# Stick-breaking attention: both heads of a pair in one ScalarE pass, carry sums in alternating buffers

### What does this kernel compute?

```python
# q, k, v: (B, S, H, Dh); 128 queries at a time
z = jnp.einsum('bqhd,bkhd->bhqk', qb, kb, preferred_element_type=jnp.float32) * scale
visible = s_idx < t_idx
log_beta = jax.nn.log_sigmoid(z)
log_keep = jnp.where(visible, jax.nn.log_sigmoid(-z), 0.0)
tail = lax.cumsum(log_keep, axis=3, reverse=True) - log_keep
a = jnp.where(visible, jnp.exp(log_beta + tail), 0.0)
out = jnp.einsum('bhqk,bkhd->bqhd', a.astype(v.dtype), vb)
```

### What was edited?

A piece is now one key block and both heads of a pair. Its scores lie in two neighbouring banks of one four-bank PSUM tensor, and each of the three ScalarE passes takes [128, 2, n] in one instruction. The turns are three rather than five. In a turn TensorE's order is: scores of this piece, carry matmuls of the piece before, value matmuls of the one before that; then, as an item of its own, the triangular matmuls of the piece before; the rest of the turn, by weight six parts of eight, is a slot for dense work. There are two PSUM pairs in place of four single banks, one e buffer of two heads in place of two of one head, and two softplus buffers in place of three. The carry is no longer added in place: VectorE reads one buffer and writes the other, copies the part that a diagonal block sees first, and GpSimd's zeroing is gone; the ones matmul on a diagonal block leaves out the first 128 columns.

```diff
@@ -197,9 +196,9 @@
     def x_sb(u):
         p = SBP[u % NT]
         out = []
-        for t in range(len(p) + 4):
-            f = 512 - p[min(t, len(p) - 1)][3]
-            out += [("sa", u, t, f), ("sb", u, t, 3 * f)]
+        for t in range(len(p) + 2):
+            f = 512 - p[min(t, len(p) - 1)][2]
+            out += [("sa", u, t, f), ("sb", u, t, f), ("rest", u, t, 6 * f)]
         return out
...
-            s0, _, _, s3 = lags(i, len(ps), 4)
+            s0, s1, s2 = lags(i, len(ps), 3)
             if s0 is not None:
-                pair, hh, kb, ql = ps[s0]
+                pair, kb, ql = ps[s0]
                 sb_no[(u, s0)] = len(sb_list)
                 sb_list.append((u, s0))
-                bk.use((u, "z", s0), s0 % 4)
-                if hh == 0 and kb == 4 * T + 3:
-                    lkz_c.add((u, pair, 0))
-                    lkz_c.add((u, pair, 1))
+                bk.use((u, "z", s0), s0 % 2 * 2)
+                if kb == 4 * T + 3:
                     kv_no[(u, "s", pair)] = len(kv_end)
                     kv_end.append((u, "o", pair))
-            if s3 is not None and ps[s3][2] > 0:
-                lks_c.add((u, s3))
+            if s1 is not None:
+                bk.use((u, "c", s1), s1 % 2 * 2)
+                if ps[s1][1] > 0:
+                    lks_c.add((u, s1))
+            if s2 is not None and ps[s2][1] == 4 * T + 3:
+                bk.use((u, "o", ps[s2][0]), 4)
         elif kind == "sb":
             ps = SBP[T]
-            _, s1, s2, s3, s4 = lags(i, len(ps), 5)
...
@@ -398,10 +395,11 @@
         Qm = arena.take([128, 8, 512], BF16)
         o_sb = [arena.take([128, 4, 512], BF16) for _ in range(2)]
         o_ml = arena.take([128, 4, 512], BF16)
-        e_sb = [arena.take([128, 512], F32) for _ in range(2)]
-        sp_sb = [arena.take([128, 512], BF16) for _ in range(3)]
-        a_sb = [arena.take([128, 512], BF16) for _ in range(4)]
-        LKS = [arena.take([128, 512], BF16) for _ in range(4)]
+        e_sb = arena.take([128, 2, 512], F32)
+        sp_sb = [arena.take([128, 2, 512], BF16) for _ in range(2)]
+        a2_sb = [arena.take([128, 2, 512], BF16) for _ in range(2)]
+        a_sb = [a2_sb[i // 2][:, i % 2, :] for i in range(4)]
+        carry = [arena.take([128, 2, 512], BF16) for _ in range(2)]
         stage = arena.take([128, 8 * 512], BF16)
         kmst = stage.rearrange("p (a b) -> p a b", a=8)
         kst = stage[:, 0:4 * 512].rearrange("p (a b) -> p a b", a=4)
...
@@ -440,7 +438,10 @@
         rt1 = tmp[:, 1024:1024 + NB * 16].rearrange("p (a b) -> p a b", a=NB)
         ki = tmp[:, 1536:1536 + NB * 16].bitcast(I32).rearrange("p (a b) -> p a b", a=NB)
 
-        banks = [es.enter_context(nc.psum_tensor("pb%d" % i, [128, 512], F32)) for i in range(8)]
+        quad = es.enter_context(nc.psum_tensor("pq", [128, 4 * 512], F32))
+        banks = [quad[:, i * 512:(i + 1) * 512] for i in range(4)]
+        banks += [es.enter_context(nc.psum_tensor("pb%d" % i, [128, 512], F32)) for i in range(4, 8)]
+        twin = {i: quad[:, i * 512:(i + 2) * 512].rearrange("p (a b) -> p a b", a=2) for i in (0, 2)}
         full = [sem("full%d" % i) for i in range(8)]
         free = [sem("free%d" % i) for i in range(8)]
 
...
                     if s0 is not None:
-                        pair, hh, kb, ql = ps[s0]
+                        pair, kb, ql = ps[s0]
                         kn = kv_no[(u, "s", pair)]
-                        p = fill((u, "z", s0))
-                        if hh == 0 and kb == 4 * T + 3:
+                        fill((u, "z", s0))
+                        if u and s0 == 0:
+                            last = len(MLP[(u - 1) % NT]) - 1
...
+                        p = twin[s0 % 2 * 2]
...
-                        ins = pe.matmul(p[:, 0:512 - ql], lhsT=kslot[kn % 2][:, kb * 128:(kb + 1) * 128], rhs=Qz[u % 2][:, 2 * pair + hh, ql:512],
-                                        start=True, stop=kb < 4 * T, skip_group_check=True)
-                        if kb >= 4 * T:
...
+                        for hh in range(2):
+                            ins = pe.matmul(p[:, hh, 0:512 - ql], lhsT=kslot[kn % 2][:, kb * 128:(kb + 1) * 128], rhs=Qz[u % 2][:, 2 * pair + hh, ql:512],
+                                            start=True, stop=kb < 4 * T, skip_group_check=True)
+                            if kb >= 4 * T:
+                                ins = pe.matmul(p[:, hh, 0:128], lhsT=ident, rhs=nstrict, start=False, stop=True, skip_group_check=True)
                         ins.then_inc(full[at[(u, "z", s0)][0]])
-                elif kind == "sb":
-                    ps = SBP[T]
...
+                    if s1 is not None and ps[s1][1] < 4 * T + 3:
+                        pair, kb, ql = ps[s1]
+                        first_col = 128 if kb >= 4 * T else 0
+                        fill((u, "c", s1))
+                        p = twin[s1 % 2 * 2]
+                        pe.wait_ge(d_lks, lks_c.at[(u, s1 - 1)])
+                        for hh in range(2):
+                            pe.matmul(p[:, hh, first_col:512 - ql], lhsT=nones, rhs=carry[(sb_no[(u, s1)] - 1) % 2][:, hh, ql + first_col:512],
+                                      start=False, stop=False, skip_group_check=True)
                     if s2 is not None:
-                        pair, hh, kb, ql = ps[s2]
-                        n = 512 - ql
-                        p = fill((u, "c", s2))
...
-                        wait_sp(pe, u, s2)
-                        two = kb < 4 * T + 3
-                        ins = pe.matmul(p[:, 0:n], lhsT=ntri, rhs=sp_sb[g % 3][:, 0:n], start=False, stop=not two, skip_group_check=True)
-                        if two:
-                            pe.wait_ge(d_lks, lks_c.at[(u, s2 - 2)])
-                            ins = pe.matmul(p[:, 0:n], lhsT=nones, rhs=LKS[(pair % 2) * 2 + hh][:, ql:512], start=False, stop=True, skip_group_check=True)
-                        ins.then_inc(full[at[(u, "c", s2)][0]])
-                    if s4 is not None:
-                        pair, hh, kb, ql = ps[s4]
-                        k = a_no[(u, "s", s4)]
+                        pair, kb, ql = ps[s2]
...
+                        for hh in range(2):
+                            for q in range(ql // 128, 4):
+                                last = kb == 0 and hh == 1 and q == 3
+                                ins = pe.matmul(banks[4][:, q * 128 + hh * 64:q * 128 + hh * 64 + 64], lhsT=a2_sb[k % 4 // 2][:, hh, q * 128 - ql:q * 128 - ql + 128],
...
+                elif kind == "sb":
+                    ps = SBP[T]
+                    s1 = lags(i, len(ps), 2)[1]
+                    if s1 is not None:
+                        pair, kb, ql = ps[s1]
+                        fill((u, "c", s1))
+                        p = twin[s1 % 2 * 2]
+                        wait_sp(pe, u, s1)
+                        for hh in range(2):
+                            ins = pe.matmul(p[:, hh, 0:512 - ql], lhsT=ntri, rhs=sp_sb[sb_no[(u, s1)] % 2][:, hh, 0:512 - ql], start=False, stop=True, skip_group_check=True)
+                        ins.then_inc(full[at[(u, "c", s1)][0]])
...
                     ps = SBP[T]
-                    s1 = lags(i, len(ps), 2)[1]
-                    if s1 is not None:
-                        n = 512 - ps[s1][3]
-                        g = sb_no[(u, s1)]
-                        p = is_full(act, (u, "z", s1))
-                        if g >= 2:
-                            act.wait_ge(d_sp, g - 1)
-                        act.activation(out=e_sb[g % 2][:, 0:n], in_=p[:, 0:n], func=AF.Exp).then_inc(freed((u, "z", s1)))
+                    s0 = lags(i, len(ps), 1)[0]
+                    if s0 is not None:
+                        n = 512 - ps[s0][2]
+                        g = sb_no[(u, s0)]
+                        is_full(act, (u, "z", s0))
+                        if g >= 1:
+                            act.wait_ge(d_sp, g)
+                        act.activation(out=e_sb[:, :, 0:n], in_=twin[s0 % 2 * 2][:, :, 0:n], func=AF.Exp).then_inc(freed((u, "z", s0)))
                 elif kind == "sb":
                     ps = SBP[T]
-                    _, s1, _, s3, _ = lags(i, len(ps), 5)
-                    if s3 is not None:
-                        n = 512 - ps[s3][3]
-                        k = a_no[(u, "s", s3)]
-                        p = is_full(act, (u, "c", s3))
+                    s0, s1 = lags(i, len(ps), 2)
+                    if s1 is not None:
+                        n = 512 - ps[s1][2]
+                        k = a_no[(u, "s", s1)]
+                        is_full(act, (u, "c", s1))
                         wait_av(act, k - 4)
-                        act.activation(out=a_sb[k % 4][:, 0:n], in_=p[:, 0:n], func=AF.Exp).then_inc(freed((u, "c", s3)))
-                    if s1 is not None:
-                        n = 512 - ps[s1][3]
-                        g = sb_no[(u, s1)]
-                        is_taken(act, (u, "z", s1))
```

(169 more changed lines are left out.)

4 lines of the change are left out of this document (1 added, 3 removed).

### What did one profiled run look like?

How to read it: one execution, slowest core, us unless ns; L and a number is a source line. 1 busy time by engine, 2 the same in 40 slices (tenths; PEclk the granted TensorE clock), 3 DMA queues, 4 the chain that set the end, 5 groups by cost and what they waited for, 6 DMA issues and landing times.

```text
span 2839.1 us, 64388 instructions; the slowest of 8 cores (2808.2 to 2839.1 us)
## 1 busy us (share of the span) xinstructions
PE 2285.4 (80%) x17568; PEld 1397.2 (49%) x17568; DVE 1509.9 (53%) x3230; ACT 1850.2 (65%) x4367; POOL 306.3 (11%) x355
## 2 busy tenths in 40 slices
PE   1667667877889888898878787989889887898677
PEld 1334344445554565544654465546554454546425
DVE  2233335653557645466347734675557534574574
ACT  2365756565767888787555577677767888783432
POOL 1000001310002100022002200120002100021021
PEclk8887889989999999999999999999999999999899
DMA  5623437947434333243444344444334232243433
GB/s 136 148 82 104 101 87 159 203 118 176 131 115 136 108 106 135 85 128 115 130 152 133 106 136 133 149 136 127 130 105 139 75 111 99 79 128 108 147 105 112
DMA packets 121268, 348.80 MB, mean 123 GB/s; under 512 B 12000, under 2 KB 44512, under 8 KB 120928
## 3 DMA queue, kind: packets, MB, share of 16 engines
q1 hardware_dynamic: 114592, 319.65, 35.5%
q0 software_dynamic: 6336, 25.04, 5.5%
HBM read 308.92 MB, written 60.75 MB: 130 GB/s over the span
## 4 chain that ended last, share of the span: by engine, by line
PE 52%; DVE 12%; issue 12%; ACT 10%; DMA 10%; POOL 2%; ACTq 1%; DVEq 1%; SPq 0%; POOLq 0%
PE pb L748 12%; PE pb L758 11%; PE pb L737 4%; PE pb L693 3%; PE pb L633 3%; PE pb L586 3%; DVE arena L1183 3%; DVE arena L1184 2%; PE pb L601 2%; POOL arena L1252 2%; PE pb L604 2%; DMA b_up<-arena 2%; DVE arena L966 2%; PE pb L653 2%; DMA arena<-x 2%
## 5 line engine op out<-in xcount | busy, mean ns | idle before, releaser
L748 PE MATMUL pb<-arena 128*128 128x512 bf16 x2816 | 676.3, 384 | 50.4 <-DVE arena L1184 47.6
L966 DVE TENSOR_TENSOR arena<-arena 128x512 bf16<-128x512 bf16 (+8 forms) x1298 | 341.0, 281 | 175.4 <-ACT arena L890 65.1
L748 PEld LDWEIGHTS pb<-arena 128*128 128x128 bf16 x2816 | 257.7, 98 | 357.2 <-issue 99.8
L932 ACT ACTIVATE arena<-pb,arena 128x512 f32<-128x512 f32 x352 | 275.7, 783 | 233.5 <-POOL arena L1252 220.7
L808 ACT ACTIVATE arena<-pb 128x512 f32<-128x512 f32 (+3 forms) x640 | 345.0, 539 | 102.0 <-PE pb L589 67.0
L817 ACT ACTIVATE arena<-pb 128x512 bf16<-128x512 f32 (+3 forms) x640 | 346.7, 542 | 90.2 <-PE pb L617 87.4
L836 ACT ACTIVATE arena<-pb 128x512 bf16<-128x512 f32 (+3 forms) x640 | 315.5, 547 | 117.5 <-PE pb L636 59.6
L827 ACT ACTIVATE arena<-arena 128x512 bf16<-128x512 f32 (+3 forms) x640 | 369.4, 577 | 22.4 <-DVE arena L966 19.5
L1252 POOL TENSOR_TENSOR arena<-arena 128x512 bf16<-128x512 f32 x176 | 223.6, 1271 | 1450.4 <-DVE arena L1192 1450.2
L758 PE MATMUL pb<-arena 128*128 128x256 bf16 x2816 | 340.2, 281 | 33.9 <-POOL arena L1252 16.2
L1183 DVE SCALAR_TENSOR_TENSOR arena<-pb,arena 128x511 f32<-128x511 f32 x352 | 263.0, 747 | 182.9 <-ACT arena L936 152.4
(11 more groups left out here) (97 smaller groups left out, 2778.7 us busy)
## 6 DMA issues: line engine op xcount, KB each, us to landing
arena<-b_up SPq DMA_DIRECT2D x154, 512.0 KB, 3.9
arena<-b_dn SPq DMA_DIRECT2D x56, 704.0 KB, 5.0
arena<-x SPq DMA_DIRECT2D x64, 512.0 KB, 6.4
arena<-b_in SPq DMA_DIRECT2D x42, 512.0 KB, 5.1
out<-arena SPq DMA_DIRECT2D x32, 512.0 KB, 3.0
arena<-b_out SPq DMA_DIRECT2D x28, 512.0 KB, 4.7
arena<-w_up POOLq DMA_DIRECT2D x22, 512.0 KB, 8.8
b_up<-arena SPq DMA_DIRECT2D x22, 512.0 KB, 9.1
```

The lines of the kernel that those rows point to most:

```text
L748: ins = pe.matmul(p[:], lhsT=wu[:, kc, part * 128:(part + 1) * 128], rhs=hF[:, kc, :], start=(kc == 0), stop=(kc == 7))
L966: return dve.tensor_tensor(out=out, in0=a, in1=b_, op=op)
```

### How fast was the old version?

| what | value |
|---|---|
| median of 3 runs | 2841.23 us (2839.81 to 2853.49) |
| profiled execution: its own time | 2840.62 us |
| profiled execution: span of the slowest core | 2839.1 us (cores 2808.2 to 2839.1) |
| TensorE matmul busy | 2285.4 us (80%) |
| ScalarE busy | 1850.2 us (65%) |
| VectorE busy | 1509.9 us (53%) |
| GpSimd busy | 306.3 us (11%) |
| granted TensorE clock, mean by core | 0.934 to 0.939 |

### What did the forecast say?

The prediction took TensorE and ScalarE to wait for each other in the stick-breaking stages, neither full. Of the 129 us wait, taken as the cap, some 60% comes off: 2,841 - 75 = 2,766 us, range 2,690 to 2,860.

### Faster or slower?

Slower: a run takes 2.4% more time than it did.

The kernel after took 2916.31 us (median of 4 runs) against 2843.07 us before: ratio 1.0235, 95% interval 1.021 to 1.0261, so 2.35% slower, about 69 us. The profiled execution's slowest core took 2910.3 us against 2839.1.

What follows compares the result with a forecast made beforehand.

Steps and rivals of the forecast that it cites:

- A pair of heads saves 2 x 167 + 205 = 539 ns; 172 us in all: ScalarE's exp and ln passes: wider instructions save fixed cost, 539 ns a pair, 172 us of ScalarE time over 320 pairs.
- TensorE's score matmuls waited 129 us for the exp that frees their bank; some 75 us of it comes back: TensorE's score matmuls: the 129 us wait for the exp caps the gain; some 60%, about 75 us, is recovered.
- The pipeline is now shorter, so a good part of the wait will come back in another form: TensorE's turn between exps, one other piece in flight: part of the wait returns, so only some 60% of 129 us counts.
- The rival that the prediction named: ScalarE finds triangular matmuls late: 0.2 us more on each of 320 turns, about 2,905 us; slower by over 0.5%: 0.20.

### Why was the prediction wrong?

The change made the kernel 2.35% slower (ratio 1.0235, interval 1.021 to 1.0261; 2912 us against 2843), where 2,766 us, 2.6% faster, had been forecast. The main cause is that TensorE now feeds ScalarE later. The kernel works in turns of one key block for a pair of heads, and in each ScalarE makes three passes: the exp of the scores, the ln, and the second exp, which gives the attention weights. The new pipeline holds only two such pieces in two PSUM pairs, and the matmuls that ScalarE waits for come after others on TensorE, dense work among them: the exp of the scores waited 291.5 us instead of 102.0, and ScalarE's idle time as a whole grew by 130 us, while its busy time fell by 59. The wider passes, which should have paid for it, were worth some 20 us.

**"A pair of heads saves 2 x 167 + 205 = 539 ns; 172 us in all": this step failed.** It took the durations that the rows list (610 ns for 512 columns, 278 for 128) for time that ScalarE spends, and their intercept for a cost of each instruction. In the trace of before, passes that follow one another start 477 to 520 ns apart: a good part of what is listed overlaps with the next instruction. Six one-head passes took some 2.95 us at best, and three two-head passes 2.95 too, since the next score exp waits for the ln to leave the single e buffer. A wide pass saves 50 ns at best over two (2 x 477 - 904). With the passes cut back to one head in the kernel after, it took 2932 us instead of 2912. The Trainium skill tells of such an overlap: "ScalarE: Activation LUTs" (What ACT_TABLE_LOAD costs) has back-to-back activations overlap by about 93 ns. "Perfetto Trace Analysis" (Optimizing Scalar/DVE Operations), also of the Trainium skill, has the write-acknowledgement half of an instruction's data-access overhead overlap with the next instruction. This trace agrees that they overlap, but by some 133 ns (610 listed, 477 apart).

**"TensorE's score matmuls waited 129 us for the exp that frees their bank; some 75 us of it comes back": this step fell too.** That wait fell only to 96.5 us. It is not the price of slow passes alone but of few banks: scores of a piece cannot start before the exp of the piece that last held the same banks, and in the trace of after TensorE waits 1.38 us for it in a full turn that has no dense work.

**"The pipeline is now shorter, so a good part of the wait will come back in another form": right in kind, too small in size.** The rival that the prediction named put a price of 0.2 us a turn on it and gave 2,905 us; the measured 71 us between the two spans are 0.22 us for each of 320 turns. That the number is so near is partly luck, as the place was another: the rival had the second exp wait for its triangular matmuls, and that wait grew by 24 us, while the score exp, behind the dense slot, gained 190. **The dense slot has no term in the prediction at all**, and it alone costs 69 us, as shown next.

Two things make the short pipeline slow. The first is its loop. In a full turn the second exp, scores, carry, values, triangle and the next second exp follow one another, 3.07 us, and TensorE idles 1.38 us of it. With the dense work taken out of the attention stages, the eight of them (one for each unit of 512 queries) took 979 us after and 860 before; by an estimate from a unit that kept nearly the full clock, some 60 of the 118 us are the loop, and the rest came with a lower clock that TensorE was granted in that kernel. In these runs ScalarE was busy 178 of 181 us in the last unit of the first sequence with the old pipeline, four heads in four banks, and 174 of 190 with the new one. A second e buffer brought nothing (ratio 1.0229 against 1.0235), since that loop, not the ln, then sets the turn.

The second is where dense work may stand. Dense work within that loop lengthens it: with it split evenly around the triangle the kernel took 2936 us. Gathered behind the triangle, as in the change, it costs too: the old kernel, with only its dense work gathered in one slot a pair, took 2912 us, with the score exp's wait doubled. Set side by side:

| median us | dense work spread evenly | dense work gathered in one slot a pair |
|---|---|---|
| pipeline of before (five turns, four banks) | 2843 | 2912 |
| pipeline of after (three turns, two pairs) | 2936 | 2912 |

The two costs do not add. Either the gathered slot with the old pipeline (+69 us) or the new pipeline with spread dense work (+93 us) is enough for the whole loss, and how the 69 us of the change itself divide between them is not settled. Of the eight units, counted from 0, unit 5 looks like the gathered slot (+25 us; +32 with the slot alone), unit 7 like the loop (+16 us; +5 with the slot alone). A pipeline with a third PSUM pair, which would tell, was not tried.

### What carries over to other kernels?

Take what an engine's instruction costs from the distance between starts of instructions that follow one another, not from the listed duration: here 477 ns, not 610, which made a forecast saving of 172 us into 20. Where two engines feed each other, ask how many pieces are in flight before asking how long one takes; here a wider instruction halved the number of independent buffers, which lengthened the loop and left no good place for other work. When work is woven into such a loop, test the weave alone: moving the dense items, with the same instructions, cost 69 us.

### What did the runs show of the hardware?

In the kernel with the dense work taken out of the attention stages, the new pipeline left TensorE idle for 1.38 us of each full turn, and in parts of it TensorE was granted the lower of its two levels. In unit 0 the granted clock was 0.97 with the old pipeline and 0.58 with the new one, in unit 1 1.00 and 0.81, in unit 3 1.00 and 0.98. The two levels are 1.2 and 2.4 GHz, so 0.58 is mostly the lower one. In unit 1 the new pipeline's full turn took 3.06 us at the upper level and up to 4.52 us at the lower; a stretch at 0.50, and two second exps in it, 4.52 us apart:

```profile
426.00:440.00 14.00, 10.09 (x43) 3.84 (x44) 2.57 (x6) 9.80 (x11) 0.00 (x0) 0.50 0.33 79
```

```profile
432.64 1.02 ACT L837 ACTIVATE arena<-pq 128x1024 bf16<-128x1024 f32 x1 [0.84 <-PE pq L638]
...
437.16 1.02 ACT L837 ACTIVATE arena<-pq 128x1024 bf16<-128x1024 f32 x1 [1.16 <-PE pq L638]
```

What TensorE did before the clock fell: in units 1, 2, 5 and 6 of one core each of the 15 falls came during the first four turns of a head pair or right behind them, which are those of the diagonal blocks, three of them short. Long rows of full turns, in units 3 and 7, kept the upper level with the same 1.38 us of idle time.

In the whole kernel the mean by die went from 0.935 to 0.936 down to 0.917 to 0.922. It is hardly the main cause: TensorE's busy time did not grow (2285.4 to 2273.8 us), its idle time did, by 83 us; the old kernel with its dense work gathered was as slow as the change at 0.929 to 0.937, and the even split slower still at 0.929 to 0.933. What the lower clock costs in the change is not settled: in unit 5 it fell from 0.97 to 0.90, and to 0.91 with the gathered slot alone.
